# Gate slots of the adaLN output gate in groups of four, collected in one PSUM bank

**Profile.** One profiled execution on the slowest core, in us unless ns is written; L12 is line 12 of the kernel. 1 busy time (PEld: TensorE's weight loads), 2 busy tenths in 40 slices (PEclk: granted clock), 3 DMA queues, 4 the chain that ended last, 5 costly groups with the idle time before them and its releaser, 6 DMA issues.

```text
span 1088.2 us, 17346 instructions; the slowest of 8 cores (1073.0 to 1088.2 us)
## 1 busy us (share of the span) xinstructions
PE 969.8 (89%) x6584; PEld 683.1 (63%) x6584; DVE 507.7 (47%) x931; ACT 451.8 (42%) x975; POOL 547.6 (50%) x513
## 2 busy tenths in 40 slices
PE   2586866999999999999999999999999997998877
PEld 0131133768787787878787866886555555777644
DVE  1012245464635455455546484346202118448866
ACT  1231123545455454545454555443312113446654
POOL 2002235675757676757676687567312128542212
PEclk9989868999999999999999999999999998999999
DMA  9899942555656555655556477567764665678996
GB/s 242 257 313 276 315 134 63 141 160 135 167 139 166 134 153 134 163 138 144 154 128 173 124 207 222 162 192 210 205 182 151 179 194 156 158 220 218 291 268 221
DMA packets 137605, 200.99 MB, mean 185 GB/s; under 512 B 11293, under 2 KB 63766, under 8 KB 136884
## 3 DMA queue, kind: packets, MB, share of 16 engines
q1 hardware_dynamic: 129024, 184.59, 59.9%
q10 hardware_dynamic: 8052, 14.66, 4.3%
q0 software_dynamic: 448, 0.65, 0.5%
HBM read 197.20 MB, written 2.66 MB: 184 GB/s over the span
## 4 chain that ended last, share of the span: by engine, by line
PE 64%; DMA 16%; DVE 7%; POOL 6%; issue 4%; ACT 2%; SPq 1%; ACTq 0%; POOLq 0%; DVEq 0%
PE ps L1802 26%; PE ps L1826 16%; DMA wide_raw<-in_ada_w 9%; PE ps L1546 3%; POOL wlo L527 3%; PE ps L1787 3%; PE ps L1488 3%; PE ps L1797 2%; DMA raw<-in_w_in 2%; PE ps L1821 2%; DVE wlo L527 2%; DMA raw<-in_w_out 2%; PE ps L1617 1%; DVE H L527 1%; PE ps L1604 1%
## 5 line engine op out<-in xcount | busy, mean ns | idle before, releaser
L527 POOL TENSOR_TENSOR wlo<-raw,whi 128x512 fp32r<-128x512 f32 x213 | 292.0, 1381 | 261.8 <-ACT whi L520 261.2
L1802 PE MATMUL ps<-whi,H 128*128 128x512 f32 x892 | 326.6, 414 | 20.6 <-POOL wlo L527 9.1
L520 ACT ACTIVATE whi<-raw 128x512 fp32r<-128x512 f32 x340 | 208.9, 632 | 243.9 <-DMA raw<-in_w_in 124.1
L1802 PEld LDWEIGHTS ps<-whi,H 128*128 128x128 f32 x892 | 169.0, 190 | 90.8 <-issue 24.8
L527 DVE TENSOR_TENSOR wlo<-raw,whi 128x512 fp32r<-128x512 f32 x127 | 109.6, 868 | 186.6 <-ACT whi L520 186.1
L1802 PE MATMUL ps<-wlo,H 128*128 128x512 f32 x446 | 176.1, 395 | 0.0
L1826 PE MATMUL ps<-H,whi 128*128 128x512 f32 x352 | 119.6, 422 | 0.0
L1787 PE MATMUL ps<-wide_raw,cz 128*32 128x512 f32 x256 | 72.5, 744 | 46.6 <-DMA wide_raw<-in_ada_w 45.3
L527 POOL TENSOR_TENSOR Ol<-raw,Oh 128x512 fp32r<-128x512 f32 x69 | 93.3, 1361 | 40.8 <-ACT Oh L520 40.6
L1802 PEld LDWEIGHTS ps<-wlo,H 128*128 128x128 f32 x446 | 85.1, 191 | 12.2 <-issue 0.5
L1456 POOL TENSOR_TENSOR H<-xT,H 128x512 fp32r<-128x512 f32 x16 | 23.2, 1468 | 123.4 <-ACT H L819 123.4
(11 more groups left out here) (300 smaller groups left out, 1565.0 us busy)
## 6 DMA issues: line engine op xcount, KB each, us to landing
raw<-in_w_in SPq DMA_DIRECT2D x384, 256.0 KB, 3.4
wide_raw<-in_ada_w SPq DMA_DIRECT2D x64, 512.0 KB, 9.8
raw<-in_ada_w SPq DMA_DIRECT2D x64, 256.0 KB, 3.4
raw<-in_w_out SPq DMA_DIRECT2D x40, 256.0 KB, 7.4
raw<-in_w_proj_a SPq DMA_DIRECT2D x24, 256.0 KB, 4.9
raw<-in_w_proj_b SPq DMA_DIRECT2D x20, 256.0 KB, 4.9
sig<-in_x ACTq DMA_DIRECT2D x4, 1024.0 KB, 11.7
gA<-in_w_out SPq DMA_DIRECT2D x12, 256.0 KB, 7.8
```

Source lines behind the costliest of these rows:

```text
L520: act.activation(by_block(part(n, 0)), by_block(landing(n)), ACT.Copy).then_inc(s["hi"], 1)
L527: eng.tensor_tensor(by_block(part(n, 1)), by_block(landing(n)), by_block(part(n, 0)).bitcast(F32), ALU.subtract).then_inc(s[sem], 1)
L1802: ins = mm(out, x, part(n, low), start=first and m == 0, stop=final and m == 2)
```

**Starting point.**

| | before |
|---|---|
| time, median of 3 runs | 1091.59 us (1087.87 to 1092.18) |
| the profiled execution's own time | 1089.98 us |
| its span, slowest core (all cores: 1073.0 to 1088.2) | 1088.2 us |
| TensorE matmul busy | 969.8 us, 89% |
| VectorE / ScalarE / GpSimd busy | 47% / 42% / 50% |
| granted TensorE clock, mean of the slowest core | 0.967 |
| read from HBM | 197.20 MB, 184 GB/s |

**Task.**

```python
mod = silu(c) @ ada_w + ada_b                 # ada_w (2048, 6144)
shift, scale, gate = split(mod, 3)            # gate: the last 2048 columns
h = rms_norm(x, norm_w) * (1 + scale) + shift
z = h @ w_in                                  # q|k|v of A, gates, q|k|v of B, merge gates
o_a = gated_delta_rule(conv(...)) * silu(gate_a)
o_b = band_attention(q, k, v, rel_bias) * silu(gate_b)
merged = sigmoid(m_a) * (o_a @ w_proj_a) + sigmoid(m_b) * (o_b @ w_proj_b)
y = x + gate * (merged @ w_out)
```

**Patch.** The list of slots is mixed otherwise: gate slots stand in groups of four, a group behind every second kv slot twelve times and behind every third four times, in place of about two behind every kv slot. Since k % 4 differs in a group, its four slots write four different bands of partitions. The stationary operand is read from a wider strip of zeros with silu(c) in column 3, so that quarter c puts silu(c) in column c of its 32: all 64 gate slots add up in one bank, each quarter in its own row of each band, and the bank is started once and closed once. One VectorE copy (`gate_rows`) takes it out after the last gate slot. The four spreading multiplies come later, behind the second-last quarter of proj_a: VectorE first writes a matrix `pick` that has ones in the rows r with r % 32 == c, and the multiply with it sums and spreads quarter c. The look-ahead of the splits now counts split slots only, so gate slots in between do not shorten it.

```diff
@@ -75,11 +75,7 @@
         fill += block("gate", c)
     for j in range(4):
         fill += block("proj_a", j, HEADS)
-    counts = [2] * 52 + [1] * 8 + [0] * 4
-    for c in range(4):
-        end = 24 + 8 * c
-        counts[end] -= 1
-        counts[end + 1] += 1
+    counts = [2] * 16 + [4, 0] * 12 + [4, 0, 0] * 4 + [2] * 4 + [1] * 8
     slots += mixed([slot for b in range(4) for slot in block("kv", b)], fill, counts) + fill
     for kind, count in (("proj_b", HEADS), ("out", KT)):
         for j in range(4):
@@ -145,7 +141,7 @@
 
     ends, end = [], 0
     for n in range(len(SLOTS)):
-        while end < len(SLOTS) and end <= n + LEAD[PLACES[n]] and PART_BEFORE[end] < n:
+        while end < len(SLOTS) and sum(SPLIT[n + 1:end + 1]) <= LEAD[PLACES[n]] and PART_BEFORE[end] < n and (LAND_BEFORE[end] < n or SPLIT[LAND_BEFORE[end]]):
             end += 1
         ends.append(end)
     return ends
@@ -221,7 +217,7 @@
 
 
 
-IDENT, UPPER, BLOCK, PAIR, LEVEL2, ROWS_A, ROWS_B, STACK_A, STACK_B = 0, 1, 2, 3, 4, 7, 8, 9, 10
+IDENT, UPPER, BLOCK, PICK, LEVEL2, ROWS_A, ROWS_B, STACK_A, STACK_B = 0, 1, 2, 3, 4, 7, 8, 9, 10
 LEVELS = (2, 3, 4, 5, 6)
 NCONST = 11
 
@@ -234,7 +230,7 @@
     out[IDENT] = r == c
     out[UPPER] = same & (r <= c)
     out[BLOCK] = same
-    out[PAIR] = -1.0 * ((r % CH // 2 == c % CH // 2) & (r % CH > c % CH))
+    out[PICK] = r % 32 == c
     out[ROWS_A] = (r < CH) & (c >= 0)
     out[ROWS_B] = (r >= CH) & (c >= 0)
     rr, cc = r % CH, c % CH
@@ -256,7 +252,7 @@
 y_q qn qT_ps qT at_ps at s_load sa_ps vn sb_ps ss_new s_out so ss_o y_o on ot_ps o_hi o_lo
 own_free own_done kv_free_act kv_free_dve k_sq k_x k_y k_y2 k_fin v_fin ck_load k_out q_sq q_x q_y q_fin
 kT_ps kT bias_load bias qk p_max p_exp p_inv pt_ps pt pv on_b otb_ps
-gate_row gate_ps gate_sb gb_load mrg_a mrg mT_ps m_hi m_lo x_tail0 x_tail1 y_sb y_out0 y_out1 cs_ps cs_sb cs_out
+gate_row gate_pick gate_ps gate_sb gb_load mrg_a mrg mT_ps m_hi m_lo x_tail0 x_tail1 y_sb y_out0 y_out1 cs_ps cs_sb cs_out
 """.split()
 
 COND_STEP = {n: i + 1 for i, n in enumerate(("cT_ps", "cT_e", "cT", "cz"))}
@@ -304,7 +300,7 @@
         eye = con[:, IDENT, :]
         modT = sb("modT", [P, 2 * KT])
         vecT = sb("vecT", [P, 2, P])
-        cz = sb("cz", [P, KT, 32])
+        cz = sb("cz", [P, KT, 35])
         gz = [P, HEADS, T]
         beta, gg, Gc, nGc, eG, egl = (sb(n, gz) for n in ("beta", "gg", "Gc", "nGc", "eG", "egl"))
         glb = sb("glb", [P, 2, HEADS, T])
@@ -319,7 +315,7 @@
         Oh = sb("Oh", [P, KT, P], F32R)
         Ol = sb("Ol", [P, KT, P], F32R)
         mrow = sb("mrow", [P, SLOT])
-        ones = sb("ones", [P, P])
+        pick = sb("pick", [P, P])
         rows = sb("rows", [P, 2, P])
         mhalf = sb("mhalf", [P, 16])
         wbs = sb("wbs", [P, KT, 2, 16], F32R)
@@ -396,6 +392,8 @@
 
         K_AT, V_AT = [end_of("kv", 0), end_of("kv", 2)], [end_of("kv", 1), end_of("kv", 3)]
         PROJ_A_BANK, PROJ_BANK = (NAT, NAT, NAT, 0), (2, 3)
+
+        SPREAD = end_of("proj_a", 2) + 2
 
         SS, XX, YY, TT, S_KB, S_KBG, S_KG = range(7)
 
@@ -1141,12 +1139,15 @@
                               (V_AT[g] + BAND["o_scale"] + V_STEP * i, ob_scale(h)), (V_AT[g] + BAND["o_low"] + V_STEP * i, ob_low(h))]
 
 
-            def gate_row(c):
-                def go():
-                    dve.wait_ge(s["used"], LAST_SLOT["gate", c] + 1)
+            def gate_rows():
+                dve.wait_ge(s["used"], LAST_SLOT["gate", 3] + 1)
+                dve.tensor_copy(mrow[:, :], bank(NAT)).then_inc(s["gate_row"], 1)
+
+            def gate_pick(c):
+                def go():
                     if c:
                         dve.wait_ge(s["gate_ps"], c)
-                    dve.tensor_copy(mrow[:, :], ps[:, NAT, :]).then_inc(s["gate_row"], 1)
+                    dve.tensor_copy(pick[:, :], con[:, PICK, c:c + 1].to_broadcast([P, P])).then_inc(s["gate_pick"], 1)
                 return go
 
             def gate_add(c):
@@ -1193,7 +1194,8 @@
                     link(dve.tensor_tensor(y, bank(STA + j % 2), gate[:, SLOT * j:SLOT * (j + 1)], ALU.mult))
                     dve.tensor_tensor(y, y, xo[:, j % 2, :], ALU.add).then_inc(s["y_sb"], 1)
                 return go
-            steps += [(end_of("gate", c), gate_row(c)) for c in range(4)] + [(end_of("gate", c) + 4, gate_add(c)) for c in range(4)]
+            steps.append((end_of("gate", 3), gate_rows))
+            steps += [(SPREAD + 7 * c, gate_pick(c)) for c in range(4)] + [(SPREAD + 7 * c + 4, gate_add(c)) for c in range(4)]
             steps += [(end_of("proj_a", j), merge_a(j)) for j in range(4)]
             steps += [(end_of("proj_b", j), merge(j)) for j in range(4)] + [(end_of("proj_b", j) + 3, merged_low(j)) for j in range(4)]
             steps += [(end_of("out", j) + 1, residual(j)) for j in range(4)]
@@ -1241,14 +1243,13 @@
 
             dve.memset(cz[:, :, :], 0.0)
             dve.memset(onec[:, :], 1.0)
-            dve.memset(ones[:, :], 1.0)
             dve.memset(mhalf[:, :], -0.5).then_inc(s["mhalf"], 1)
             dve.wait_ge(s["cond"], COND_STEP["cT_e"])
             link(dve.tensor_scalar(ce[:, :], ce[:, :], 1.0, None, ALU.add))
             link(dve.reciprocal(ce[:, :], ce[:, :]))
             dve.tensor_tensor(cv[:, :], cv[:, :], ce[:, :], ALU.mult).then_inc(s["cond"], 1)
             dve.wait_ge(s["cond"], COND_STEP["cT"])
-            dve.tensor_copy(cz[:, :, 0], cv[:, :]).then_inc(s["cond"], 1)
+            dve.tensor_copy(cz[:, :, 3], cv[:, :]).then_inc(s["cond"], 1)
 
             def x_norm(t, k):
                 if k == 0:
@@ -1709,10 +1710,14 @@
 
             def gate_spread(c):
                 def go():
-                    pe.wait_ge(s["gate_row"], c + 1)
-                    mm(bank(NAT), ones[:, :], mrow[:, :], start=True, stop=True).then_inc(s["gate_ps"], 1)
-                return go
-            steps += [(end_of("gate", c) + 3, gate_spread(c)) for c in range(4)]
+                    pe.wait_ge(s["gate_pick"], c + 1)
+                    if c:
+                        pe.wait_ge(s["gate_sb"], c)
+                    else:
+                        pe.wait_ge(s["mrg_a"], 3)
+                    mm(bank(NAT), pick[:, :], mrow[:, :], start=True, stop=True).then_inc(s["gate_ps"], 1)
+                return go
+            steps += [(SPREAD + 7 * c + 2, gate_spread(c)) for c in range(4)]
 
             def merged_turn(j):
                 def go():
@@ -1784,17 +1789,16 @@
                 pe.wait_ge(ada_landed[m % ADA_RING], 16 * (m // ADA_RING + 1))
                 for half in range(2):
                     j = ada_tile(k, half)
-                    ins = mm(ps[32 * j:32 * j + 32, 2 * (c % 2) + half, :], cz[:, k, :], wide_raw[:, m % ADA_RING, half * SLOT:(half + 1) * SLOT],
+                    ins = mm(ps[32 * j:32 * j + 32, 2 * (c % 2) + half, :], cz[:, k, 3:35], wide_raw[:, m % ADA_RING, half * SLOT:(half + 1) * SLOT],
                              start=k == FIRST_OF[half, j], stop=k == LAST_OF[half, j])
                 ins.then_inc(s["ada_used"], 1)
 
             def gate_slot(n, c, k):
                 if k == 0 and c == 0:
                     pe.wait_ge(s["own_free"], 14)
-                if k == 0 and c:
-                    pe.wait_ge(s["gate_sb"], c)
                 j = k % 4
-                mm(ps[32 * j:32 * j + 32, NAT, :], cz[:, k, :], landing(n), start=k < 4, stop=k >= KT - 4).then_inc(s["used"], 1)
+                mm(ps[32 * j:32 * j + 32, NAT, :], cz[:, k, 3 - c:35 - c], landing(n), start=c == 0 and k < 4, stop=c == 3 and k >= KT - 4,
+                   skip_group_check=True).then_inc(s["used"], 1)
 
             def three(out, Xh, Xl, n, first, final):
 
@@ -1855,7 +1859,7 @@
 
             def proj_a(n, j, k):
                 if k == 0 and j == 0:
-                    pe.wait_ge(s["gate_sb"], 4)
+                    pe.wait_ge(s["gate_row"], 1)
                 if k == 0 and j in (1, 2):
                     pe.wait_ge(s["mrg_a"], j)
                 if k == 0 and j == 3:
```

**After the run.** Slower: a run takes 3.4% more time than it did.

The changed kernel takes 1126.1 us (median of 4 runs, 1120.23 to 1138.19) against 1089.73 us for the kernel before, a ratio of 1.034 (95% interval 1.030 to 1.038). It is slower by 36 us; a gain of about 21 us was forecast. The profiled execution took 1120.23 us (1089.98 before). Some runs fell into a slower state of the chip and are left out of every ratio here, but not out of the medians, so a ratio can differ a little from the quotient of two medians.

What follows compares the result with a forecast made beforehand. TensorE was taken to set the pace from 747 to 897 us. About 20 us of gate multiplies, 4.1 us of bank waits and perhaps 2 more, less 4 us for loads, made a net gain of 21: 1071 us, range 1062 to 1085.

Steps and rivals of the forecast that it cites:

- A group of four lasts about as long as one slot: Gate multiplies on TensorE: a group of four slots should last about 1.05 us, against 1.02 us for one slot.
- That saves 20 us of TensorE: Gate multiplies, busy 36.7 us before: 16 groups of four make 17 us, so about 20 us of TensorE time goes.
- The waits for the gate bank, 4.1 us, go: TensorE's three stops for a gate bank that VectorE still reads, 4.1 us, go, since one bank collects all rows.
- The four moved multiplies are partly hidden: Four spreading multiplies, about 1 us each, move behind proj_a, partly under a wait for weights: perhaps 2 us more gained.
- Four gate loads and a kv load are landed after some 6 us: DMA queue: a kv load behind four gate loads, 1.31 MB together, lands after some 6 us and is split after 8.
- Late loads take back 4 us: Loads through six landing places: an estimated 4 us lost over the twelve tight groups.
- The strongest way to the other side is each group waiting 1.6 to 2 us for its kv weights: Sixteen groups waiting for kv weights: 1.6 us each gives about 1092 us, 2 us each 1098; slower was given 0.03.

**Why the prediction was wrong.**

The prediction said that TensorE's time in gate multiplies would fall by 20 us and its waits for the gate bank by 4.1 us, that late loads would take back about 4 us, and that the kernel would gain about 21 us. It lost 36 (1126.1 against 1089.7 us, ratio 1.034).

**The main cause of the measured outcome is the new look-ahead rule for the splits, whose cost the prediction never asked for.** The change counts the look-ahead of the splits in split slots only; before, gate slots counted too. So it puts the split of a kv slot two kv slots ahead, six slots of the list in place of two, into the programs of ScalarE, VectorE and GpSimd, where the weights' load has only just been issued. In the trace ScalarE idled 6.25 us at such a split, with copies behind it whose input had long been there: a wait for weights that nobody needs yet holds up the small copies that TensorE needs now. TensorE stopped 6.9 us for a 0.37 us copy of one head's q, and 8.1 and 8.0 us for copies of finished banks. With the old rule put back and everything else of the change kept, the kernel took 1087.1 us, ratio 1.000 (0.997 to 1.003). With the new rule kept and the slot order of before, it still took 1113.0 us, ratio 1.026. The loss belongs to the rule, with or without groups of four. The prediction put its cost at nothing.

**Why the wait is so long.** The load that ScalarE waits for stands in the DMA queue behind four gate loads, and these wait until TensorE has used the group before. In the trace the group ended at 769.9 us, the kv loads were issued from 771.7, and ScalarE's split started at 777.45. So TensorE waits for ScalarE, ScalarE for a load, and that load could be issued only after TensorE's last gate group. With the kv loads issued ahead of the gate loads and the new rule kept, the loss disappeared (ratio 0.998, 0.994 to 1.001). With gate loads of 32 KB in place of 256 KB, which leaves out most of the gate vector, it shrank to 1.2%. The stage of the kv slots, which had grown by 33 us (median of the eight cores), gave back 19.5 of them, so the bytes carry the larger part; the other 13.6 us are put down to the late issue and the load's own time, which no run measured by themselves.

**The clock adds to it.** Behind each long stop the granted clock was at its lower level, 1.2 GHz, for some microseconds: the mean was 0.74 from 760 to 800 us on the slowest core, where it had been 1.00, and multiplies there took up to 0.63 us against 0.39. This is part of the loss and follows from the stops; no run measured it by itself.

**Term by term.**

- "A group of four lasts about as long as one slot": right. It took 1.06 us. This is also what the Trainium skill states, in "TensorE: Matmul & The Clock Gate", section "Why this matters for your kernels": outputs that start at different multiples of 32 PSUM partitions fall into different column groups of the array and run side by side. The trace agrees, for float32 operands, with 1.02 us for one slot and 1.06 us for four.
- "That saves 20 us of TensorE": too much. The multiplies' busy time fell from 36.7 to 22.2 us, so by 14.5. Steps of the attention are hung between the slots of two of the sixteen groups and break them up, so that there are 19 pieces of 1.06 us and not 16: with gate loads so small that none was late, the multiplies were busy 20.2 us. The other 2 us are groups that start before all of their loads are there and last up to 2.3 us.
- "The waits for the gate bank, 4.1 us, go": right. With only the one bank and the late spreading the kernel had no such wait, and ran at 0.998 (0.995 to 1.001) of before.
- "The four moved multiplies are partly hidden": neither shown nor refuted. With only the one bank and the late spreading, what lies behind the kv slots took 113.3 us in place of 111.5 (medians of the eight cores), but cores of one execution lie up to 6 us apart there.
- "Four gate loads and a kv load are landed after some 6 us": about right. The split that waited for the kv load started 7.5 us after the gate group had ended. What was wrong is who is held up by it.
- "Late loads take back 4 us": mis-sized, even without the new rule. With groups of four and the old rule TensorE waited 18.7 us for low parts of the split weights, against 8.9 us with the slot order of before (medians of the eight cores), so 10 us and not 4. On top of that comes a term that the prediction doesn't have: 5.0 us on every core, at the end of the kv slots, for VectorE's merge step of proj_a, since the new order has no kv slots left between the second and the third quarter of proj_a, where the order of before has four. Together 15 us, against 13 us less gate busy time (36.8 to 23.6): the whole gain of the grouping is spent. Issuing the kv loads ahead of the gate loads cut the waits for split weights to 5 to 10 us and stretched the gate groups instead (2.93 us for one of them, 32 to 37 us busy in all). With six landing places, neither of the two load orders gave both kv and gate slots their weights in time.
- "The strongest way to the other side is each group waiting 1.6 to 2 us for its kv weights": this named the wrong wait. After the change TensorE waited only 7.4 us for split weights while the gate slots ran (745 to 935 us); what it waited for was the other work of the engines that make the split, held behind the early splits.

What stays open: it was not tried whether more landing places would let the groups keep their 13 us, nor whether kv slots put back between the quarters of proj_a would save the 5.0 us; and no run shows how much of the loss is the clock.

**What to carry to other kernels.**

When work is hung into the in-order program of an engine, what matters is not only that it is early enough, but that what it waits for will have arrived by then: an early wait for a late load stops everything behind it. So for each look-ahead, ask when its load is issued and what that issue waits for, and follow the chain back to the engine that is to be kept busy. And packing slots of one kind together makes their loads come together as well: with few landing places the time saved on the multiplies can come back as a wait on the loads. A new order also moves the places where one step must wait for another, as the 5.0 us for the merge step show: look at those as well.

**What the runs showed of the hardware.**

- Float32 multiplies with 32 stationary columns and 512 moving ones, into four different 32-partition bands of one bank: 1.02 to 1.05 us for one, 1.05 for two, 1.06 for three and 1.06 for four, so the fourth is as free as the second.
- Four gate loads of 256 KB and two kv loads were issued from 769.9 us on, and the split that waited for a kv load started 7.5 us later. Cutting the four to 32 KB shortened the longest stops for qT from 6.6 to 5.0 us on core 0, much less than in proportion to the bytes.
- After a stop of TensorE of 6.4 to 8.1 us the granted clock was 0.50 for 3 us or more of full work in three cases that were read (779 to 782, 797 to 800 and 924 to 928 us on the slowest core), and 0.64 in the 4 us behind another.
